# Dense expert gates: one-hots made 512 columns wide on VectorE, even steps gated there in one instruction

## The chip, the cores and the metric

The kernel runs on one core of a Trainium2 chip. The metric is the device time of one execution in microseconds (us); lower is better. The work of a core is done by TensorE (matmuls, PE in the profile; its weight loads are PEld), VectorE (DVE), ScalarE (ACT), GpSimd (POOL) and the queue that issues the transfers (SP).

## The reference

The reference is a transformer with two blocks on 512 tokens of width 1024, everything in float32. What matters here is the feed-forward part of the first block, in which each token chooses among 128 x 128 experts by two keys:

```python
def peer_ffn(xn, w_query, sub_keys, expert_down, expert_up):
    ...
        top_s, top_i = lax.top_k(s, PEER_TOPK)
        cand_i = (top_i[:, :, 0, :, None] * N_KEYS + top_i[:, :, 1, None, :]).reshape(...)
        best_s, pos = lax.top_k(cand_s, PEER_TOPK)
        eid = jnp.take_along_axis(cand_i, pos, axis=-1)
        gate = jax.nn.softmax(best_s, axis=-1)
        u = jnp.take(expert_down, eid, axis=0)
        act = jax.nn.gelu(jnp.einsum('thkd,td->thk', u, xb).astype(jnp.float32), approximate=False)
        v = jnp.take(expert_up, eid, axis=0)
        return jnp.einsum('thk,thkd->td', (gate * act).astype(v.dtype), v)
    ...
```

With 8 heads and 16 picks per head each token has 128 picks. A pick is a first key, a second key and a gate.

## The kernel before

The kernel does not gather experts. It computes all 16384 of them for all tokens with dense matmuls and multiplies the activations by a dense matrix of gates, which is zero for experts that a token did not choose. The change lies in the stage that builds this dense matrix, `gates_dram`; it stands between the choice of the picks and the feed-forward loops.

**What a step computes.** The tile `picks_t` holds on its 128 partitions the 128 picks and along its columns the 512 tokens, in three rows: first key (0), second key (1) and gate (2). For a token, `hot1` is the 128 x 128 one-hot matrix of the first keys (pick by key) and `hot2` that of the second keys, multiplied by the gate of the pick. One matmul hot1^T x hot2 (L1213) sums over the picks and gives the token's 128 x 128 gates. A step has four tokens (QUAD), so 4 x 128 = 512 columns, and the stage has 128 steps. `hot1` and `hot2` have four buffers each (HOTS).

**The engines in this stage.**
- VectorE makes the one-hots in a loop of 32 turns with 4 steps each (L1171). For every step it waits until TensorE has finished the matmuls of the step four before, which frees the buffer (`dense_ready`, L1173), and makes `hot1` for the four tokens in one instruction of 512 columns, a comparison of a constant row of numbers (`iota`) with the keys, both broadcast (L1168, TENSOR_TENSOR). In odd steps `hot2` is made by the same kind of instruction, without the gate. In even steps `hot2` is made by four instructions of 128 columns, one per token, which compare with the key and multiply by the gate in one go (L1180, TENSOR_SCALAR); the last one signals `hot2_ready`.
- GpSimd multiplies the odd steps' `hot2` by the gates, in place, in one instruction of 512 columns (L1193), and signals `hot2_gated`. It also splits the weights: `lo_step` (L132 to L137) subtracts the rounded weights from the raw ones, 1024 columns, once for each unit of eight steps. It stands in GpSimd's program behind the gate of the unit's first odd step and ahead of that of its second, and waits for ScalarE's rounded weights.
- TensorE multiplies each step's one-hots (L1213; each of the four fp32 matmuls shows as two in the profile), and behind that one chunk of three 512-column matmuls of an unrelated product, the experts' down products that are computed ahead (`multiply_chunk`, L144 to L146). It waits for `hot1_ready`, for `hot2_ready` or `hot2_gated`, and for the PSUM bank of the step two before (`dense_copied`). Its loop has 4 turns of 4 units of 8 steps.
- ScalarE copies each step's gates from PSUM into `gates_stage` (L1233) and once per unit rounds the weights (L129) and copies the unit's product (L956).
- The SP queue loads weights, stores products and, every 16 steps, stores a half of `gates_stage`.

Behind the 128 steps there are four more units of the down product (`ups.product`, L160 in the trace), and then the feed-forward loops begin. The order of this work is set by the engines' programs and semaphores alone.

The lines as the profile numbers them:

Of the kernel before, what the change touches and what calls it, by code (L numbers as in the profile page):

```python
# [9 lines left out]
ALU = mybir.AluOpType  # L10
# [3 lines left out]
P = 128  # L14
T = 512
# [149 lines left out]
def build_program(nc, aps, out_t, stop=99):  # L165
# [7 lines left out]
    with ctx:  # L173
# [7 lines left out]
        def sb(name, shape, dt=F32, c=None):  # L181
            name = fresh(name)
            return (c or ctx).enter_context(nc.sbuf_tensor(name, shape, dt))

        def sig(name):
            return Signal(ctx, nc, name)
# [358 lines left out]
        with nc.Block() as block:  # L545
            @block.gpsimd
            def _(pool):
                nc.gpsimd.memset(ones[:], 1.0).then_inc(ones_set.sem, 1)
                nc.gpsimd.memset(eps_ap[:], EPS).then_inc(ones_set.sem, 1)
# [361 lines left out]
        picks_t = sb("picks_t", [P, 3, T], F32, peer_stack)  # L911
        iota = sb("iota", [P, P], F32, peer_stack)
# [62 lines left out]
        with peer_local, nc.Block() as block:  # L975
# [14 lines left out]
            hot = sb("place_one_hot", [P, 2, PICKS, TOPK], F32, local)  # L990
# [151 lines left out]


        hot1_ready, hot2_ready, dense_ready, dense_copied = (sig(n) for n in ("first_one_hots_ready", "gated_one_hots_ready", "dense_gates_ready", "dense_gates_copied"))
        hot2_raw, hot2_gated = sig("odd_second_one_hots_ready"), sig("odd_second_one_hots_gated")
        gates_stored = [sig(f"gates_stored{k}") for k in range(2)]
        ups_loaded = sig("up_group_loaded")
        group = sb("up_group", [P, C, T], F32, peer_stack)
        QUAD = 4
        HOTS = 4  # L1150
        GSTEPS = GT // QUAD
        LOOP_TOKENS = 2 * GT
        LOOP_STEPS = LOOP_TOKENS // QUAD
# [4 lines left out]
        with ExitStack() as local, nc.Block() as block:  # L1158
            hot1 = [sb("hot1", [P, QUAD, P], F32, local) for _ in range(HOTS)]
            hot2 = [sb("hot2", [P, QUAD, P], F32, local) for _ in range(HOTS)]  # L1160
# [3 lines left out]

            @block.vector
            def _(dve):
                def one_hots(hot, r, i, k):
                    return nc.vector.tensor_tensor(hot[:, :, :], iota[:, :].unsqueeze(1).to_broadcast([P, QUAD, P]),  # L1168
                                                   picks_t[:, r, bass.ds(i * (HOTS * QUAD) + k * QUAD, QUAD)].unsqueeze(2).to_broadcast([P, QUAD, P]),
                                                   ALU.is_equal)  # L1170
                with dve.Fori(0, T // QUAD // HOTS) as i:  # L1171
                    for k in range(HOTS):
                        dve.wait_ge(dense_ready.sem, i * HOTS + (k + 1))  # L1173
                        one_hots(hot1[k], 0, i, k).then_inc(hot1_ready.sem, 1)
                        if k % 2:
                            one_hots(hot2[k], 1, i, k).then_inc(hot2_raw.sem, 1)
                            continue
                        for t in range(QUAD):
                            token = i * (HOTS * QUAD) + (k * QUAD + t)
                            ins = nc.vector.tensor_scalar(hot2[k][:, t, :], iota[:, :], picks_t[:, 1, bass.ds(token, 1)], picks_t[:, 2, bass.ds(token, 1)],  # L1180
                                                          ALU.is_equal, ALU.mult)
                        ins.then_inc(hot2_ready.sem, 1)

            @block.gpsimd
            def _(pool):
# [1192 lines left out]
```

## Time and profile before

| | |
|---|---|
| median of 3 runs | 3469.89 us (3468.11 to 3470.27) |
| span of the profiled execution, first to last instruction | 3468.2 us |
| median of the runs less that span | 1.7 us |
| mean granted TensorE clock over the span | 0.948 |
| the stage with the change, by the first and last of its one-hots | 743.1 to 1002.9 us |

The profiled execution has no time of its own beside its span; the 1.7 us are what the runs have around it. Reading it: busy time is the time in which an engine had an instruction under way, waits inside an instruction's record included. The time of an instruction runs from its start to its last write, and the next one of the same engine can start before that. TensorE is busy for most of the span, VectorE for half of it; which of them ends last differs from stage to stage, so the stage's own rows decide.

### The profile page before, as it was taken

The page shows a single profiled execution, that of the slowest core. Times are in us where ns is not written, and L with a number is a line of the kernel's source. Part 1 is how long each engine was busy: PE and PEld are TensorE (multiplying, and loading weights), DVE is VectorE, ACT ScalarE, POOL GpSimd, SP SyncE. Part 2 cuts the span into 40 slices and gives each one's busy share as a digit, 9 for nine tenths or more (in the row PEclk, how much of TensorE's full clock was granted, in tenths as well). Part 3 has the DMA queues.
Part 4 walks back from the last instruction along what each step waited for, and adds up shares of the span by engine and source line. Part 5 has one row for each costly group of instructions (what it writes and reads, how often), then busy time and mean ns, then how long its engine had stood idle before and what let it go on. Part 6 is the DMA issues. An engine that isn't in the chain of part 4 may idle for free. (4 is left out here: it accounts for less than half of the span.)

```text
span 3468.2 us, 40822 instructions
## 1 busy us (share of the span) xinstructions
PE 3209.6 (93%) x14684; PEld 2506.8 (72%) x14684; DVE 1800.2 (52%) x3019; ACT 1083.1 (31%) x1540; POOL 490.7 (14%) x296
## 2 busy tenths in 40 slices
PE   8868999988889999999999999979898899989998
PEld 6622778876677888788888886658776778668886
DVE  4452449979955555444444445543224445444444
ACT  3152322233334334222222224231113233442223
POOL 0100005544442222000000000223220000000000
PEclk9985999999999999999999999979789999999999
DMA  4200224435455554333333332200002223122222
GB/s 140 70 0 11 101 74 137 137 116 199 184 194 211 180 180 167 106 118 121 118 118 117 119 117 93 67 9 1 1 1 85 85 88 130 38 82 95 92 95 73
DMA packets 105603, 352.93 MB, mean 102 GB/s; under 512 B 10241, under 2 KB 11137, under 8 KB 103970
## 3 DMA queue, kind: packets, MB, share of 16 engines
q1 hardware_dynamic: 105506, 351.65, 30.0%
q8 instruction: 59, 0.97, 0.1%
q14 instruction: 38, 0.31, 0.0%
HBM read 299.18 MB, written 52.43 MB: 101 GB/s over the span
## 5 line engine op out<-in xcount | busy, mean ns | idle before, releaser
L129 ACT ACTIVATE weights_hi<-weights_raw 128x1024 fp32r<-128x1024 f32 x459 | 478.2, 1052 | 774.3 <-PE psum L146 371.0
L160 PE MATMUL psum<-act_hi,weights_hi 128*128 128x512 f32 x1368 | 546.8, 400 | 31.8 <-DVE act_lo L348 15.6
L137 DVE TENSOR_TENSOR weights_lo<-weights_raw,weights_hi 128x1024 fp32r<-128x1024 f32 x399 | 502.4, 1267 | 88.0 <-ACT weights_hi L129 86.8
L160 PE MATMUL psum<-act_lo,weights_hi 128*128 128x512 f32 x1368 | 544.2, 398 | 0.0
L160 PE MATMUL psum<-act_hi,weights_lo 128*128 128x512 f32 x1368 | 543.7, 397 | 0.0
L146 PE MATMUL psum<-inner_hi,weights_hi 128*128 128x512 f32 x1280 | 506.4, 396 | 2.1 <-DVE inner_lo L1491 2.1
L146 PE MATMUL psum<-inner_hi,weights_lo 128*128 128x512 f32 x1280 | 505.6, 395 | 0.0
L146 PE MATMUL psum<-inner_lo,weights_hi 128*128 128x512 f32 x1280 | 505.6, 395 | 0.0
L160 PEld LDWEIGHTS psum<-act_hi,weights_hi 128*128 128x128 f32 x1368 | 259.2, 189 | 101.3 <-issue 36.3
L160 PEld LDWEIGHTS psum<-act_hi,weights_lo 128*128 128x128 f32 x1368 | 259.3, 190 | 63.1
L160 PEld LDWEIGHTS psum<-act_lo,weights_hi 128*128 128x128 f32 x1368 | 259.4, 190 | 62.2 <-issue 0.5
L146 PEld LDWEIGHTS psum<-inner_hi,weights_hi 128*128 128x128 f32 x1280 | 239.9, 187 | 63.8 <-DVE inner_lo L1491 4.2
L146 PEld LDWEIGHTS psum<-inner_hi,weights_lo 128*128 128x128 f32 x1280 | 239.9, 187 | 58.8
L146 PEld LDWEIGHTS psum<-inner_lo,weights_hi 128*128 128x128 f32 x1280 | 239.9, 187 | 58.4
L1373 DVE TENSOR_TENSOR x<-x,psum 128x512 f32<-128x512 f32 x96 | 65.9, 686 | 312.1 <-PE psum L146 312.1
L137 POOL TENSOR_TENSOR weights_lo<-weights_raw,weights_hi 128x1024 fp32r<-128x1024 f32 x60 | 150.3, 2507 | 451.1 <-ACT weights_hi L129 450.0
L1213 PEld LDWEIGHTS psum<-hot 128*128 128x128 f32 x1024 | 128.8, 192 | 79.5 <-DVE hot L1180 28.9
L1213 PE MATMUL psum<-hot 128*128 128x128 f32 x1024 | 142.4, 282 | 42.4 <-DVE hot L1180 21.7
L1352 DVE TENSOR_TENSOR inner_activated<-psum,rstd 128x512 f32<-128x512 f32 x96 | 66.4, 691 | 215.5 <-PE psum L160 215.5
L1328 ACT ACTIVATE inner_activated<-inner_activated 128x512 f32<-128x512 f32 x96 | 60.9, 635 | 310.4 <-DVE inner_activated L1352 310.4
L1180 DVE TENSOR_SCALAR hot<-iota,picks_t 128x128 f32<-128x128 f32 x256 | 149.8, 644 | 0.0
L160 PE MATMUL psum<-mlp_act_hi,weights_hi 128*128 128x512 f32 x320 | 128.5, 402 | 6.1 <-PEq L390 3.3
(351 smaller groups left out, 4628.1 us busy)
## 6 DMA issues: line engine op xcount, KB each, us to landing
weights_raw<-in_u_experts SPq DMA_DIRECT2D x256, 512.0 KB, 3.6
gates_dram<-gates_stage SPq DMA_DIRECT2D x8, 4096.0 KB, 12.2
gates_of_group<-gates_dram SPq DMA_DIRECT2D x16, 2048.0 KB, 11.3
weights_raw<-in_u_mlp SPq DMA_DIRECT2D x64, 512.0 KB, 3.5
ups_dram<-up_products SPq DMA_DIRECT2D x64, 256.0 KB, 2.2
up_group<-ups_dram SPq DMA_DIRECT2D x8, 2048.0 KB, 8.9
weights_raw<-in_u_in SPq DMA_DIRECT2D x24, 512.0 KB, 3.6
weights_raw<-in_u_merge SPq DMA_DIRECT2D x24, 512.0 KB, 3.6
```

Of the source, the lines that this page charges most:

```text
L129: self.nc.scalar.activation(self.hi[slot][:, :, :], self.raw[:, slot, :].rearrange("p (c n) -> p c n", c=C), ACT.Copy).then_inc(self.hi_re ...
L137: eng.tensor_tensor(self.lo[slot][:, :, :], self.raw[:, slot, :].rearrange("p (c n) -> p c n", c=C), self.hi[slot][:, :, :].bitcast(F32), ...
L146: mm = self.nc.tensor.matmul(out, w[slot][:, c, :], a[:, c, :], start=c == 0 and n == 0, stop=c == C - 1 and n == 2)
L160: mm = self.nc.tensor.matmul(out, w[slot][:, c, :], a[:, j, 0:tokens], start=first and n == 1, stop=last and n == 3 * len(chunks))
L1180: ins = nc.vector.tensor_scalar(hot2[k][:, t, :], iota[:, :], picks_t[:, 1, bass.ds(token, 1)], picks_t[:, 2, bass.ds(token, 1)], ALU.is_e ...
L1213: mm = nc.tensor.matmul(psum[:, k, t * P:(t + 1) * P], hot1[c % HOTS][:, t, :], hot2[c % HOTS][:, t, :], start=True, stop=True)
L1328: nc.scalar.activation(raw_act[:, k % 2, :], raw_act[:, k % 2, :], function).then_inc(activated.sem, 1)
L1352: nc.vector.tensor_tensor(raw_act[:, k % 2, :], psum[:, k % RING, :], rstd[:], ALU.mult).then_inc(read.sem, 1)
L1373: nc.vector.tensor_tensor(x[:, d, :], x[:, d, :], psum[:, 4 + d % RING, :], ALU.add).then_inc(out_free.sem, 1)
```

## The change

In the stage of the dense gates VectorE's program is written anew, with a new semaphore `hot2_own`. The loop has 4 turns of 32 steps. Each step has a 512-wide `hot1` and a 512-wide `hot2` without the gate, for even and odd steps alike. The even step's `hot2` is multiplied by the gates on VectorE, in place, by one 512-wide instruction, which stands behind the two one-hots of the following odd step. The odd step's `hot2` is gated on GpSimd as before. The programs of the other engines are the same.

```diff
         hot1_ready, hot2_ready, dense_ready, dense_copied = (sig(n) for n in ("first_one_hots_ready", "gated_one_hots_ready", "dense_gates_ready", "dense_gates_copied"))
+        hot2_own = sig("even_second_one_hots_ready")
         hot2_raw, hot2_gated = sig("odd_second_one_hots_ready"), sig("odd_second_one_hots_gated")
...
-                def one_hots(hot, r, i, k):
+                def one_hots(hot, r, i, n):
                     return nc.vector.tensor_tensor(hot[:, :, :], iota[:, :].unsqueeze(1).to_broadcast([P, QUAD, P]),
-                                                   picks_t[:, r, bass.ds(i * (HOTS * QUAD) + k * QUAD, QUAD)].unsqueeze(2).to_broadcast([P, QUAD, P]),
+                                                   picks_t[:, r, bass.ds(i * LOOP_TOKENS + n * QUAD, QUAD)].unsqueeze(2).to_broadcast([P, QUAD, P]),
                                                    ALU.is_equal)
-                with dve.Fori(0, T // QUAD // HOTS) as i:
-                    for k in range(HOTS):
-                        dve.wait_ge(dense_ready.sem, i * HOTS + (k + 1))
-                        one_hots(hot1[k], 0, i, k).then_inc(hot1_ready.sem, 1)
-                        if k % 2:
-                            one_hots(hot2[k], 1, i, k).then_inc(hot2_raw.sem, 1)
-                            continue
-                        for t in range(QUAD):
-                            token = i * (HOTS * QUAD) + (k * QUAD + t)
-                            ins = nc.vector.tensor_scalar(hot2[k][:, t, :], iota[:, :], picks_t[:, 1, bass.ds(token, 1)], picks_t[:, 2, bass.ds(token, 1)],
-                                                          ALU.is_equal, ALU.mult)
-                        ins.then_inc(hot2_ready.sem, 1)
+
+                def gate_own(i, n):
+                    dve.wait_ge(hot2_own.sem, i * (LOOP_STEPS // 2) + (n // 2 + 1))
+                    hot = hot2[n % HOTS]
+                    nc.vector.tensor_tensor(hot[:, :, :], hot[:, :, :],
+                                            picks_t[:, 2, bass.ds(i * LOOP_TOKENS + n * QUAD, QUAD)].unsqueeze(2).to_broadcast([P, QUAD, P]),
+                                            ALU.mult).then_inc(hot2_ready.sem, 1)
+                with dve.Fori(0, T // LOOP_TOKENS) as i:
+                    for n in range(LOOP_STEPS):
+                        dve.wait_ge(dense_ready.sem, i * LOOP_STEPS + (n + 1))
+                        one_hots(hot1[n % HOTS], 0, i, n).then_inc(hot1_ready.sem, 1)
+                        if n % 2:
+                            one_hots(hot2[n % HOTS], 1, i, n).then_inc(hot2_raw.sem, 1)
+                            gate_own(i, n - 1)
+                        else:
+                            one_hots(hot2[n % HOTS], 1, i, n).then_inc(hot2_own.sem, 1)
```

## Rows read from the trace of the kernel before

**Rows 1.** The page: span, and busy time of each engine with its share.

```profile
span 3468.2 us, 40822 instructions
PE 3209.6 (93%) x14684; PEld 2506.8 (72%) x14684; DVE 1800.2 (52%) x3019; ACT 1083.1 (31%) x1540; POOL 490.7 (14%) x296
```

**Rows 2.** Busy time of each engine in the stage's stretch.

```profile
core 0: us, PE busy (x) PEld busy (x) DVE busy (x) ACT busy (x) POOL busy (x), PEclk, DMA share, GB/s
743.00:1003.00 260.00, 220.74 (x1385) 178.84 (x1386) 259.88 (x448) 97.63 (x157) 122.03 (x79) 0.99 0.45 169
```

**Rows 3.** Groups by line, 740 to 1030 us: busy us, mean ns, idle before.

```profile
L1180 DVE TENSOR_SCALAR hot<-iota,picks_t 128x128 f32<-128x128 f32 x256 | 149.8, 644 | 0.0
...
L1168 DVE TENSOR_TENSOR hot<-iota,picks_t 128x512 f32<-128x512 f32 x192 | 120.6, 679 | 13.0 <-PEq L1202 13.0
```

**Rows 4.** By line, whole span: duration ns min/median/max, first and last start us.

```profile
L1168 DVE TENSOR_TENSOR hot<-iota,picks_t x192: 673/679/691, 743.1 to 1002.9; 128x512 f32<-128x512 f32 x192
...
L1180 DVE TENSOR_SCALAR hot<-iota,picks_t x256: 331/336/2484, 743.7 to 1002.0; 128x128 f32<-128x128 f32 x128
```

**Rows 5.** Timeline of VectorE, one pair of steps: start us, us, engine and line.

```profile
822.81 1.88 DVE L1168 TENSOR_TENSOR hot<-iota,picks_t 128x512 f32<-128x512 f32 x3
...
824.62 1.06 DVE L1180 TENSOR_SCALAR hot<-iota,picks_t 128x128 f32<-128x128 f32 x1
...
825.60 0.59 DVE L1180 TENSOR_SCALAR hot<-iota,picks_t 128x128 f32<-128x128 f32 x2
...
826.37 0.68 DVE L1168 TENSOR_TENSOR hot<-iota,picks_t 128x512 f32<-128x512 f32 x1
```

**Rows 6.** Timeline of GpSimd: a split, a gate in mid-stage, the last gate.

```profile
812.81 2.37 POOL L137 TENSOR_TENSOR weights_lo<-weights_raw,weights_hi 128x1024 fp32r<-128x1024 f32 x1
...
824.27 1.33 POOL L1193 TENSOR_TENSOR hot<-hot,picks_t 128x512 f32<-128x512 f32 x1 [2.23 <-DVE hot L1168]
...
1003.75 1.04 POOL L1193 TENSOR_TENSOR hot<-hot,picks_t 128x512 f32<-128x512 f32 x1 [2.23 <-DVE hot L1168]
```

**Rows 7.** Other stages: wide VectorE instructions beside GpSimd, by line and timeline.

```profile
L1124 DVE TENSOR_TENSOR place_one_hot<-iota,best_places_f x8: 2291/3392/4502, 540.6 to 713.4; 128x2048 f32<-128x2048 f32 x8
...
540.62 6.71 DVE L1124 TENSOR_TENSOR place_one_hot<-iota,best_places_f 128x2048 f32<-128x2048 f32 x2
...
542.68 2.49 POOL L137 TENSOR_TENSOR weights_lo<-weights_raw,weights_hi 128x1024 fp32r<-128x1024 f32 x1 [3.19 <-ACT weights_hi L129]
...
L137 DVE TENSOR_TENSOR weights_lo<-weights_raw,weights_hi x399: 1208/1218/2068, 8.4 to 3437.8; 128x1024 fp32r<-128x1024 f32 x200
...
1085.13 2.54 POOL L1440 TENSOR_TENSOR up_group<-up_group,rstd 128x512 f32<-128x512 f32 x2
...
1086.71 2.05 DVE L137 TENSOR_TENSOR weights_lo<-weights_raw,weights_hi 128x1024 fp32r<-128x1024 f32 x1 [7.26 <-ACT weights_hi L129]
```

**Rows 8.** Timeline of TensorE's steps, a unit's start with ScalarE, the last step.

```profile
802.21 1.13 PE L1213 MATMUL psum<-hot 128*128 128x128 f32 x8 [0.89 <-issue]
...
803.87 1.06 PE L1213 MATMUL psum<-hot 128*128 128x128 f32 x8
...
810.99 1.06 PE L1213 MATMUL psum<-hot 128*128 128x128 f32 x8
...
811.68 1.05 ACT L129 ACTIVATE weights_hi<-weights_raw 128x1024 fp32r<-128x1024 f32 x1
...
1004.89 1.13 PE L1213 MATMUL psum<-hot 128*128 128x128 f32 x8
```

## The prediction

> **What bounds the kernel now.** The page comes first: TensorE is busy for 93% of the span and VectorE for 52% [rows 1], so a change on VectorE is worth something only in a stage where VectorE ends last. The change touches one stage, the one that builds the dense gates, so I read the busy times of that stretch next. From 743 to 1003 us VectorE is busy for 259.88 of 260 us, TensorE for 220.74, ScalarE for 97.63 and GpSimd for 122.03, at a granted clock of 0.99 [rows 2]. VectorE has no gap: the stage lasts as long as its instruction stream. The table by line says what fills it [rows 3]: 256 narrow gated one-hots of L1180 with a mean of 644 ns, and 192 wide one-hots of L1168 with a mean of 679 ns. Their spreads differ [rows 4]: L1168 never leaves 673 to 691 ns, while L1180 has a median of 336 ns and a maximum of 2484, so its records sum to 256 x 0.644 = 164.9 us, of which 256 x 0.336 = 86.0 are work and 78.9 are stalls. The reader should ask what it stands still for.
>
> The timeline of one pair of steps answers [rows 5, 6]. VectorE issues three wide instructions (822.81 to 824.62, so 0.603 us each), then the first narrow one, whose successor starts 0.98 us later (824.62 to 825.60), then three at 0.257 us each (825.60 to 826.37 is 0.77). Meanwhile GpSimd starts its gating instruction of the odd step at 824.27 and ends it at 825.60. Alone, at the end of the stage, it takes 1.04 us; here it takes 1.33. So it first waits some 0.29 us for the wide instruction that VectorE is running, and then VectorE's next instruction waits 0.98 - 0.257 = 0.72 us for GpSimd. **The two engines exclude each other.** The same holds for the split of the weights on GpSimd, 2.37 us at 812.81, once per unit of eight steps [rows 6]; it causes the L1180 maximum.
>
> Check against the whole stage: 64 pairs x (1.81 + 4 x 0.257 = 2.84) = 181.8 us, 63 exposed gates x 0.72 = 45.4 us. VectorE runs from 743.1 to the last L1168 at 1002.9, which occupies it for 0.6: 260.4 us [rows 4]. What is left, 33.2 us, is 16 splits at 2.08 us each; and 45.4 + 33.2 = 78.6 is the 78.9 of stalls above. The stage is explained: VectorE's work plus GpSimd's time in the shared resource.
>
> **The change, part by part.** (1) Removed: 256 narrow instructions, 4 x 0.257 = 1.03 us per pair. (2) Added: for an even step one wide one-hot, of the same form as L1168, and one wide multiplication in place, of the same shape and type. I price both at 0.603, since L1168 has a spread of 18 ns over 192 instructions. The multiplication itself does not occur on VectorE in this shape with both inputs in SBUF; its form does on GpSimd (L1193). Together 1.21 us. So VectorE's own work goes from 2.84 to 5 x 0.603 = 3.015 us per pair: +0.175 us, or +11.2 us over 64 pairs. Wider is not cheaper here: a narrow instruction covers 128 columns in 0.257 us, four of them 512 columns in 1.03, and the fused compare-and-multiply needs one pass where the wide form needs two.
>
> (3) What stands behind GpSimd. The instruction that follows the odd one-hot is now the multiplication instead of the next step's first one-hot; GpSimd asks about 0.25 us into it, as now, waits until it ends, and then the next wide one-hot waits, where now a narrow instruction waits. Do wide ones wait at all? In the dense stage none is ever caught by GpSimd. The nearest rows are the two wide one-hots of the stage before, L1124, which compare a broadcast iota with broadcast values in the same way: 2.29 us at least and 4.50 at most; the pair of them at 540.62 lasts 6.71 us beside a split at 542.68 [rows 7]. So they wait too. How long? The second of them must have begun at 547.33 - 2.29 = 545.04, which is 0.13 us before the split's end at 545.17. The subtraction L137 at 1086.71 takes 2.05 us instead of the median 1.22, so it began at 1087.54, again 0.13 before GpSimd's end at 1087.67 [rows 7]. A narrow L1180 goes on 0.26 us before that end (824.62 + 1.06 - 0.34 = 825.34 against 825.60) [rows 5, 6]. So a wide instruction is let go 0.12 us later: a gate costs 0.72 + 0.12 = 0.84 us, 63 x 0.12 = +7.6 us, and a split 2.08 + 0.12 = 2.20 us, 16 x 0.12 = +1.9 us. Lower bound: nothing more than now, 0.72 and 2.08. Upper bound: the wide instruction waits to the end of GpSimd's record, +0.26 instead of +0.12. I take 0.12 because two different lines give the same number.
>
> The Trainium skill, "SBUF — State Buffer", section "SBUF: two separate sides", calls the pair of ports that VectorE and GpSimd share an exclusive lock, held for the whole instruction, and counts VectorE instructions with two SBUF inputs among those that take it. That speaks against this change; the traces agree on the exclusion but not quite on "whole", since VectorE goes on 0.13 us before the record's end. By its wording the sum would be the upper bound, about 3502 us.
>
> (4) The new wait on VectorE for its own one-hots: between the even second one-hot and its multiplication lie two wide instructions, 1.2 us, and a wide one is complete after 0.68 us, so it costs nothing. Queued behind it are only VectorE's own instructions. If those two did not lie between, it would cost the 0.08 us by which a record outlasts its slot. (5) The loop has 4 turns of 32 steps instead of 32 turns of 4. The present turn costs nothing visible (the slot at a turn is the same 0.6 us), so I count zero; fewer turns cannot save what is not there. (6) TensorE gets the even step later, after the fifth wide instruction. It needs 1.66 us per step (802.21 to 803.87) [rows 8], 3.32 per pair, under VectorE's 3.86 with the gate; that it waits at another place costs only at the end: now the last odd step starts at 1004.89, 1.4 us after VectorE's end, and then it starts one even step, 1.66, plus some 0.15 after it: +0.4 us. No DMA is added or moved; GpSimd and the SP queue keep their instructions, and the loads ahead only get more time.
>
> **Sum.** 64 x 3.015 = 193.0, 63 x 0.84 = 52.9, 16 x 2.20 = 35.2: 281.1 us against 260.4, +20.7, and 0.4 at the end: +21.1 us. All of it lies on the path that ends the stage, and everything behind the stage starts when it ends. The profiled span of 3468.2 becomes 3489.3; the median of the runs lies 1.7 above the span, so I forecast **3491 us**. With the lower bounds the stage takes 271.7 us (+11.7 with the end, 3482 us), with the upper ones 292.1 (+32.1, 3502 us).
>
> **Rivals.** *No exclusion for wide instructions: faster.* If a wide VectorE instruction ran beside GpSimd, VectorE would need 4 x 3.015 = 12.06 us per unit and TensorE would set the pace, 8 x 1.66 = 13.28. VectorE and GpSimd would run ahead, and GpSimd would stand at the split until ScalarE has the unit's rounded weights: the unit starts at 810.99, ScalarE's 811.68 + 1.05 is 812.73, and the split starts at 812.81 [rows 6, 8]. Split and gate end at +5.25, where TensorE wants that gate at +4.98: some 0.35 us lost. 13.65 against 16.28 us per unit is -42 us, 3428 us. It decides if a wide instruction's record beside GpSimd stays at 0.68. The Trainium skill, "Advanced Engine Details and Errata", section "Mode Summary", names only instructions in a two-port mode as ones that block GpSimd; by that rule this would happen. Against it: L1193 takes 1.33 us instead of 1.04 behind L1168, and L1124 doubles beside a split. Chance 0.07.
>
> *GpSimd starves: slower still.* If VectorE's back-to-back wide instructions never let GpSimd in, it would come to its turn only when VectorE stops at the ring of four buffers, for some 2.4 us (gate 1.04, TensorE's matmuls 0.9, latencies) every two pairs: 3.015 + 1.2 + 0.6 (splits) = 4.8 us per pair, 307 us, about 3516 us. Against it: at 542.68 the split asks between two wide instructions and the second has to wait [rows 7]. Chance 0.05.
>
> *In between.* Something of GpSimd's time is covered after all, for instance because splits and gates run back to back behind one wait: half of the splits' 35 us would take the sum back to about 3473 us, within 0.2% of the time before. Nothing in the rows shows it; VectorE has no gap that could cover it. Chance 0.08, most of it within 0.2%, the rest below.
>
> **How the numbers follow.** The forecast has 0.80, with its bounds from 3482 to 3502. A measurement of this kernel tells 0.2%, 6.9 us, from no change; even the lower bound is above that. Slower: 0.80 + 0.05 = 0.85. Within: 0.06. Faster: 0.07 + 0.02 = 0.09. The range, 3480 to 3502, is the forecast's own, widened by 2 us below for the spread of the runs; it leaves out the other cases, 0.20 together.
>
> **What would show it.** In the changed profile: L1180's narrow group gone; 320 wide VectorE instructions in the stage, four kinds out of five at 0.68 us, and the one behind each gate (the next even step's first one-hot) at about 1.52, those behind a split at about 2.88; GpSimd's gate still at 1.33; VectorE still without a gap for about 281 us; TensorE's busy time unchanged, its idle time up by 20 us. Wrong if the wide instructions beside GpSimd stay at 0.68, if VectorE waits for TensorE within the stage, or if the multiplication takes another time than 0.60.

## The result and the profile after

The changed kernel takes 3491.17 us (median of 4 runs, 3489.32 to 3492.44) against 3470.08 before: a ratio of 1.0059, 95% interval 1.0045 to 1.0073. It is slower by 21 us; the forecast was 3491. That the two agree within 1 us is partly luck, since the runs of one kernel spread over 3 us and the terms were known less closely than that.

First the page of the changed kernel: its span, and the busy time of each engine. They answer to [rows 1].

```profile
span 3490.3 us, 40574 instructions
PE 3217.2 (92%) x14684; PEld 2521.8 (72%) x14684; DVE 1822.0 (52%) x2891; ACT 1083.8 (31%) x1540; POOL 494.8 (14%) x296
```

The shares hardly move. The next two views ask where the 22.1 us of span are. Busy time of each engine in the stage's stretch, and below it the groups by line (busy us, mean ns, idle before) from 740 to 1050 us; they answer to [rows 2, 3].

```profile
core 0: us, PE busy (x) PEld busy (x) DVE busy (x) ACT busy (x) POOL busy (x), PEclk, DMA share, GB/s
744.00:1024.00 280.00, 227.29 (x1385) 193.23 (x1386) 279.77 (x319) 98.12 (x157) 125.96 (x79) 0.94 0.41 157
```

```profile
L1169 DVE TENSOR_TENSOR hot<-iota,picks_t 128x512 f32<-128x512 f32 x256 | 247.0, 1022 | 13.0 <-PEq L1207 13.0
L1218 PE MATMUL psum<-hot 128*128 128x128 f32 x1024 | 149.4, 292 | 56.1 <-DVE hot L1176 55.7
...
L1198 POOL TENSOR_TENSOR hot<-hot,picks_t 128x512 f32<-128x512 f32 x64 | 84.7, 1323 | 151.0 <-DVE hot L1169 151.0
...
L1176 DVE TENSOR_TENSOR hot<-hot,picks_t 128x512 f32<-128x512 f32 x64 | 43.4, 678 | 0.0
```

VectorE still has no gap, now for 20 us longer. The wide one-hots (L1169, L1168 before) had a mean of 679 ns and now have 1022. They do not do more work each; they stand still. 256 x (1.022 - 0.679) = 87.8 us of stalls, where the forecast has 63 x 0.84 + 16 x 2.20 = 88.1. The even step's multiplication (L1176) takes what was assumed, 678 ns. TensorE, whose idle time grows from 39.3 us of its stretch to 52.7, waits for exactly that multiplication. The spread by line (min/median/max ns, first and last start us) and the timeline of one pair show who carries the stalls; they answer to [rows 4 to 6].

```profile
L1169 DVE TENSOR_TENSOR hot<-iota,picks_t x256: 675/679/2872, 744.2 to 1023.6; 128x512 f32<-128x512 f32 x128
```

```profile
823.03 0.68 DVE L1176 TENSOR_TENSOR hot<-hot,picks_t 128x512 f32<-128x512 f32 x1
...
826.88 0.68 DVE L1176 TENSOR_TENSOR hot<-hot,picks_t 128x512 f32<-128x512 f32 x1
827.48 3.33 DVE L1169 TENSOR_TENSOR hot<-iota,picks_t 128x512 f32<-128x512 f32 x4
830.73 0.68 DVE L1176 TENSOR_TENSOR hot<-hot,picks_t 128x512 f32<-128x512 f32 x1
831.34 1.52 DVE L1169 TENSOR_TENSOR hot<-iota,picks_t 128x512 f32<-128x512 f32 x1
```

```profile
819.25 2.70 POOL L137 TENSOR_TENSOR weights_lo<-weights_raw,weights_hi 128x1024 fp32r<-128x1024 f32 x1 [0.67 <-ACT weights_hi L129]
823.28 1.32 POOL L1198 TENSOR_TENSOR hot<-hot,picks_t 128x512 f32<-128x512 f32 x1 [1.33 <-DVE hot L1169]
827.13 1.33 POOL L1198 TENSOR_TENSOR hot<-hot,picks_t 128x512 f32<-128x512 f32 x1 [2.53 <-DVE hot L1169]
830.99 1.33 POOL L1198 TENSOR_TENSOR hot<-hot,picks_t 128x512 f32<-128x512 f32 x1 [2.53 <-DVE hot L1169]
```

From one multiplication to the next it is 3.85 us (826.88 to 830.73), against 3.56 for a pair before. The one-hot behind the multiplication has a record of 1.52 us (831.34) instead of 0.68: it waits 0.84 us for GpSimd's gate, which started at 830.99.

Below, "the stage" is the time from TensorE's first to its last one-hot matmul in the profile, because the rest of the kernel scatters by a few us from one profile to the next. It is 1005.7 - 744.9 = 260.8 us before and 1027.4 - 747.4 = 280.0 after. Dividing by 16 gives the time of a unit of eight steps: 16.30 and 17.50. VectorE's first one-hot comes 1.1 us later than before (744.2 against 743.1), which the change has no part in; TensorE's first step another 1.4, since the even step is ready only behind the fifth wide instruction. Counted from VectorE's first one-hot the stage grows from 262.6 to 283.2, by 20.6 us; the remaining 1.5 of 22.1 lie outside it: the 1.1 by which VectorE starts later, and scatter.

### The profile page after: what moved, and what is told of

Read it like the earlier page. It is cut to its first block and busy times, and to the rows that moved or that the text cites. A ratio compares the mean times of both kernels' runs of the same rounds, so it can differ in the third digit from the quotient of the medians.

```text
span 3490.3 us, 40574 instructions
## 1 busy us (share of the span) xinstructions
PE 3217.2 (92%) x14684; PEld 2521.8 (72%) x14684; DVE 1822.0 (52%) x2891; ACT 1083.8 (31%) x1540; POOL 494.8 (14%) x296
## 5 line engine op out<-in xcount | busy, mean ns | idle before, releaser
L1169 DVE TENSOR_TENSOR hot<-iota,picks_t 128x512 f32<-128x512 f32 x256 | 247.0, 1022 | 13.0 <-PEq L1207 13.0
L1218 PEld LDWEIGHTS psum<-hot 128*128 128x128 f32 x1024 | 139.9, 203 | 85.0 <-DVE hot L1176 77.1
L1218 PE MATMUL psum<-hot 128*128 128x128 f32 x1024 | 149.4, 292 | 56.1 <-DVE hot L1176 55.7
L1357 DVE TENSOR_TENSOR inner_activated<-psum,rstd 128x512 f32<-128x512 f32 x96 | 66.4, 692 | 214.6 <-PE psum L160 214.6
## 6 DMA issues: line engine op xcount, KB each, us to landing
gates_of_group<-gates_dram SPq DMA_DIRECT2D x16, 2048.0 KB, 11.7
```

The costliest lines, as they stand in the source:

```text
L1218: mm = nc.tensor.matmul(psum[:, k, t * P:(t + 1) * P], hot1[c % HOTS][:, t, :], hot2[c % HOTS][:, t, :], start=True, stop=True)
L1357: nc.vector.tensor_tensor(raw_act[:, k % 2, :], psum[:, k % RING, :], rstd[:], ALU.mult).then_inc(read.sem, 1)
```

## The experiments

**What is in question.** My theory: VectorE instructions with two SBUF inputs and GpSimd's instructions exclude each other, so the stage costs the sum of VectorE's slots and of GpSimd's records. Rivals: wide instructions are not stopped, and the 21 us are only the second pass over the data; the new loop costs something; the even step comes late for TensorE. Twelve kernels tell these apart. All changes are inside the stage.

**The loop alone** (even steps narrow as before, the loop of 4 turns of 32 steps):

```diff
-                            one_hots(hot2[n % HOTS], 1, i, n).then_inc(hot2_own.sem, 1)
+                            for t in range(QUAD):
+                                ins = nc.vector.tensor_scalar(hot2[n % HOTS][:, t, :], iota[:, :], ..., ALU.is_equal, ALU.mult)
+                            ins.then_inc(hot2_ready.sem, 1)
```

> The kernel before with the new loop alone: 4 turns of 32 steps on VectorE, even steps still made by four narrow compare-and-multiply instructions. My theory gives the loop's form no part in it: the time of the kernel before, 3470 us, within 2 us. Rival, the longer unrolled loop costs something (fetching of instructions, register work in front of the instructions): 3 us or more slower, and the wide instructions that replace the narrow ones cost less than I say.

3469.57 us, ratio 0.9999 (0.999 to 1.0009), stage 260.8 us as before. The loop plays no part.

**One gate left out at a time.** First GpSimd's, then VectorE's.

```diff
-                            nc.gpsimd.tensor_tensor(hot[:, :, :], hot[:, :, :], picks_t[:, 2, ...]..., ALU.mult).then_inc(hot2_gated.sem, 1)
...
-                            one_hots(hot2[n % HOTS], 1, i, n).then_inc(hot2_raw.sem, 1)
+                            one_hots(hot2[n % HOTS], 1, i, n).then_inc(hot2_gated.sem, 1)
```

> The changed kernel with GpSimd's gates of the odd steps left out (the odd steps' second one-hots stay without their gates). Exclusion theory: a gate on GpSimd costs VectorE 0.84 us although VectorE does not execute it. Without it a unit of eight steps takes 4 x 3.015 + 2.17 (split) = 14.2 us instead of 17.6, so the stage shrinks by 54 us, to about 3437 us. Rival, no exclusion for wide instructions (the 21 us come from VectorE's second pass alone): the gate runs beside VectorE, and leaving it out changes nothing, 3491 us.

3440.95 us, ratio 0.9918 (0.9901 to 0.9934); 14.3 us per unit. Instructions that VectorE does not execute, GpSimd's 64 gates, cost the kernel 50 us. VectorE's stalls, (805 - 678) ns x 256 + (713 - 678) ns x 64 = 34.8 us, are the 16 splits at 2.17 us that the theory leaves.

```diff
-                            gate_own(i, n - 1)
...
-                            one_hots(hot2[n % HOTS], 1, i, n).then_inc(hot2_own.sem, 1)
+                            one_hots(hot2[n % HOTS], 1, i, n).then_inc(hot2_ready.sem, 1)
```

> The changed kernel with VectorE's gates of the even steps left out (the even steps' second one-hots stay without their gates). Exclusion theory: the multiplication costs its own slot of 0.603 us and no more, GpSimd's gate then asks within the next step's first one-hot and stops the one behind it: 4 x (2.41 + 0.84) + 2.17 = 15.2 us per unit, 38.5 us less than the changed kernel, about 3453 us. Rival, the even step is late for TensorE and that sets the time: TensorE would get more than the slot back, and the time would fall by more than 45 us, towards TensorE's own 13.3 us per unit, 3422 us.

3451.67 us, ratio 0.9954 (0.9938 to 0.9971); 15.2 us per unit. The multiplication costs its slot and nothing else: 17.5 - 15.2 = 2.3 us for four of them, 0.57 each. So of the two gates of a pair the one that VectorE runs costs it less than the one that GpSimd runs.

**All gates on VectorE, wide, then narrow.** In both kernels GpSimd's gates are left out as above.

```diff
                             gate_own(i, n - 1)
+                            gate_own(i, n, hot2_raw, hot2_gated)
```

> The changed kernel with the odd steps' multiplication on VectorE as well, wide; GpSimd keeps only the splits. Exclusion theory: GpSimd's gate costs VectorE 0.84 us, VectorE's own one 0.603, so taking the work back from GpSimd makes VectorE faster: 4 x 3.62 + 2.17 = 16.65 us per unit, about 15 us under the changed kernel, 3476 us. Rival, no exclusion: 0.603 us more per pair on the engine that sets the time, +38 us, 3530 us.

3475.11 us, ratio 1.0017 (1.0008 to 1.0027). The time is the forecast one, but the profile shows that it comes about in another way; see below.

> The other direction: all second one-hots, odd ones too, made and gated on VectorE by four narrow instructions, GpSimd keeps only the splits (new loop of 32 steps). Exclusion theory: 4 x (1.21 + 8 x 0.257) + 2.08 = 15.1 us per unit against 16.28 before: -18 us, 3452 us. Rival, no exclusion: VectorE has 3.26 us of work per pair instead of 2.84, so it would be 27 us slower than before, 3497 us.

3451.15 us, ratio 0.9947 (0.9931 to 0.9964); 15.1 us per unit. VectorE executes 0.42 us more of its own work per pair than before, and the kernel gets 19 us faster: GpSimd's help had cost more than it took off.

**The splits on VectorE too**, also those of the four units behind the steps, so that GpSimd is idle in the stage:

```diff
+                        if n % C == C - 2:
+                            weights.lo_step(nc.vector, i, n // C + weights.AHEAD, LOOP_UNITS)
```

> As the kernel with all gates narrow on VectorE, and the splits on VectorE too (1024 columns, a slot of 1.14 us, from the same instruction in other stages), so that GpSimd does nothing in this stage. Exclusion theory: a split on GpSimd costs VectorE 2.1 us, on VectorE 1.14: 4 x 3.26 + 1.14 = 14.2 us per unit, -33 us against before, 3437 us. Rival, no exclusion: 1.14 us more per unit on VectorE than with the splits on GpSimd, 18 us slower than that kernel.

3432.87 us, ratio 0.9895 (0.9878 to 0.9911); 14.2 us per unit, as expected; the median is 4 us under the forecast, and 3 of the 37 us against the kernel before lie outside the stage (226.5 us against 260.8). With the kernel before it this is the same result twice: an instruction taken from GpSimd and given to VectorE shortens the time that VectorE determines. The kernel with all gates wide became faster too, but not by this path alone.

**The exclusion taken away, the work left where it is.** All of the changed kernel's instructions stay on their engines; each wide VectorE instruction reads one input from PSUM.

```diff
+                keys_psum, gates_psum = psum[:, 2, 0:P], psum[:, 3, :]
+                nc.vector.tensor_copy(keys_psum, iota[:, :]).then_inc(in_psum.sem, 1)
+                nc.vector.tensor_copy(gates_psum, picks_t[:, 2, :]).then_inc(in_psum.sem, 1)
+                dve.wait_ge(in_psum.sem, 2)
...
-                    return nc.vector.tensor_tensor(hot[:, :, :], iota[:, :].unsqueeze(1)...
+                    return nc.vector.tensor_tensor(hot[:, :, :], keys_psum.unsqueeze(1)...
...
-                                            picks_t[:, 2, bass.ds(i * LOOP_TOKENS + n * QUAD, QUAD)].unsqueeze(2)...
+                                            gates_psum[:, bass.ds(i * LOOP_TOKENS + n * QUAD, QUAD)].unsqueeze(2)...
```

> The changed kernel with the same instructions on the same engines, but one input of every wide VectorE instruction of the stage read from PSUM (the row of numbers, and the gates), copied there once at the start. In other stages the additions with a PSUM input keep 0.67 to 0.69 us beside GpSimd. If the exclusion is about the second SBUF input, it is gone: VectorE needs 4 x 3.05 = 12.2 us per unit, TensorE sets the time at 13.3 plus some 0.35 behind the split: 13.65 us per unit, -63 us against the changed kernel, 3428 us. Rival, GpSimd and VectorE exclude each other whatever VectorE reads: no change, 3491 us or a little more for PSUM reads.

3423.25 us, ratio 0.9867 (0.985 to 0.9883). By line in this kernel (min/median/max ns):

```profile
L1175 DVE TENSOR_TENSOR hot<-psum,picks_t x256: 679/682/693, 744.4 to 956.8; 128x512 f32<-128x512 f32 x128
...
L1204 POOL TENSOR_TENSOR hot<-hot,picks_t x64: 1033/1040/1045, 747.1 to 957.6; 128x512 f32<-128x512 f32 x64
```

Neither engine waits for the other any more: 693 ns at most instead of 2872 on VectorE, 1.04 us instead of 1.33 in all 64 gates of GpSimd. This is the direct evidence that the exclusion hangs on the second SBUF input: apart from the two copies into PSUM at the start of the stage nothing else differs. A unit takes 13.4 us, and TensorE sets the time but for one wait:

```profile
819.01 1.05 PE L1224 MATMUL psum<-hot 128*128 128x128 f32 x8
821.19 1.13 PE L1224 MATMUL psum<-hot 128*128 128x128 f32 x8 [0.43 <-DVE hot L1175]
822.86 1.05 PE L1224 MATMUL psum<-hot 128*128 128x128 f32 x8
```

```profile
817.72 2.37 POOL L137 TENSOR_TENSOR weights_lo<-weights_raw,weights_hi 128x1024 fp32r<-128x1024 f32 x1 [2.97 <-ACT weights_hi L129]
820.06 2.03 POOL L1204 TENSOR_TENSOR hot<-hot,picks_t 128x512 f32<-128x512 f32 x2
```

GpSimd stood for 2.97 us at the split, and the gate behind it, from 820.06 to about 821.1, lets TensorE's step start only at 821.19, 2.18 us behind the last one instead of 1.59. (The profile writes the wait down to VectorE; but VectorE is ahead and waits for free buffers itself, and moving the split ends the wait.) The next kernel moves the split one gate further back:

```diff
-                            if n == u * C // 2 + 1:
+                            if n == u * C // 2 + 2:
```

> As the kernel with PSUM operands, with the split one gate later in GpSimd's program (behind the unit's second gate). If TensorE waits for the second gate behind the split, this wait (0.35 us, 16 times) goes: 13.3 us per unit, 5.6 us less, 3422 us. If nothing waits there, the time stays.

3416.77 us, ratio 0.9844 (0.9827 to 0.986). In its waits from 760 to 950 us TensorE no longer appears; the stage is 205.3 us, 9.3 less than with the split in its old place. The wait was therefore worth 0.59 us per unit (2.18 - 1.59, and 16 x 0.59 = 9.4), not 0.35; that the median fell by only 6.5 is not accounted for, apart from scatter outside the stage. It is the fastest version here, 52 us under the kernel before and 74 under the changed one.

**Only the row of numbers in PSUM.**

> The changed kernel with only the row of numbers in PSUM; the even step's multiplication keeps its two SBUF inputs. If an instruction excludes GpSimd exactly when it has two SBUF inputs, only the multiplication does: GpSimd's gate asks within it and still takes 1.33 us, but the first one-hot behind it keeps 0.68 instead of 1.52; a split can stop one multiplication per unit by up to 2.2 us, which VectorE's lead over TensorE covers. TensorE sets the time as with all operands in PSUM, 3423 us, within 5 us. Rival, the exclusion is taken instruction by instruction whatever is read: 3491 us.

3431.65 us, ratio 0.9892 (0.9875 to 0.9908): outside the 5 us that I allowed. The mechanism is there. Its lines:

```profile
L1203 POOL TENSOR_TENSOR hot<-hot,picks_t x64: 1032/1322/1496, 747.7 to 965.4; 128x512 f32<-128x512 f32 x64
...
L1174 DVE TENSOR_TENSOR hot<-psum,picks_t x256: 673/681/692, 745.0 to 964.6; 128x512 f32<-128x512 f32 x128
...
L1181 DVE TENSOR_TENSOR hot<-hot,picks_t x64: 678/682/1461, 747.4 to 965.2; 128x512 f32<-128x512 f32 x64
```

The 256 instructions with one SBUF input are never stopped (692 ns), the 64 with two are (1461 at most), and GpSimd's gates wait for them again (1.32 us). What I had left out is that GpSimd, not VectorE, is late at the fourth step of each unit, whose gate stands behind the split. There its gate now waits up to 0.45 us for the multiplication, once a unit, 16 x 0.45 = 7.2 us of the 8.4; the stage is 221.8 us against 214.6, 7.2 longer.

**The kernel before with its numbers in PSUM**, narrow instructions included:

```diff
-                            ins = nc.vector.tensor_scalar(hot2[k][:, t, :], iota[:, :], ...
+                            ins = nc.vector.tensor_scalar(hot2[k][:, t, :], keys_psum, ...
```

> The kernel before with the row of numbers in PSUM for wide and narrow one-hots, everything else as it was. If exclusion by the second SBUF access is the whole matter, it is gone for both forms, and the change's own question, narrow or wide, loses its meaning: VectorE needs 3 x 0.61 + 4 x 0.26 to 0.33, some 3.0 us per pair, under TensorE's 3.2, and the time is that of the changed kernel with PSUM operands, 3423 us, within 5 us. Rival, the narrow form keeps excluding GpSimd (its speed comes from both ports): the gates and splits still stop it, and the time stays above 3450 us.

3421.39 us, ratio 0.986 (0.9844 to 0.9877). The narrow form is freed too; its records, 0.40 us instead of 0.34, are longer, which costs nothing under TensorE's pace. With the exclusion gone, wide and narrow differ by 2 us, which is within the spread of the runs, where they had differed by 21.

**The multiplication straight behind its one-hot.**

```diff
-                            gate_own(i, n - 1)
...
                             one_hots(hot2[n % HOTS], 1, i, n).then_inc(hot2_own.sem, 1)
+                            gate_own(i, n)
```

> The changed kernel with the even step's multiplication straight behind its one-hot, so that VectorE waits for the write of its own last instruction. My step (4) prices that wait at the 0.08 us by which a record outlasts its slot, perhaps 0.15 with the semaphore: +5 to +10 us over 64 pairs, 3496 to 3501 us. Rival, the place of the multiplication matters because TensorE gets the even step 1.2 us earlier: no slower or faster than the changed kernel, 3491 us or less.

3498.59 us, ratio 1.0085 (1.0069 to 1.0102): within what was expected, but by luck: the stage grew by 11.7 us, to 291.7, and the rest of this profile is 4.3 us shorter than in the changed kernel, which is no more than its scatter. The timeline:

```profile
843.75 3.33 DVE L1169 TENSOR_TENSOR hot<-iota,picks_t 128x512 f32<-128x512 f32 x4
847.22 0.69 DVE L1176 TENSOR_TENSOR hot<-hot,picks_t 128x512 f32<-128x512 f32 x1
847.83 3.33 DVE L1169 TENSOR_TENSOR hot<-iota,picks_t 128x512 f32<-128x512 f32 x4
```

From 843.75 to 847.83 a pair takes 4.08 us, 0.23 more than in the changed kernel: that is the price of waiting for one's own last write, not 0.08. (64 x 0.23 is 14.7; a split now stops the multiplication, which waits for its one-hot anyway, and so takes some of it back: its record is 2.64 us at most, where a stopped one-hot of the changed kernel has 2.87.) That TensorE gets the even step earlier made nothing faster: the rival fell.

## Why the prediction was right, point by point

- *VectorE's stream sets the stage, and the engines exclude each other*: shown. Removing the exclusion alone takes away 68 us, work and engines unchanged.
- *(2), two wide slots for four narrow ones, +0.175 us per pair*: the multiplication has 678 ns, as assumed.
- *(3), wide instructions are stopped for 0.84 us by a gate and 2.20 by a split*: the records are 1.52 and 2.87 at most, less 0.68 is 0.84 and 2.19. The 0.12 us by which a wide instruction is let go later than a narrow one, taken from two other stages, holds here.
- *(4)*: no wait in the changed kernel, as said. The price that it would have without the two instructions between was mis-sized: 0.23 instead of 0.08 us.
- *(5), the loop costs nothing*: shown.
- *(6), TensorE needs 1.66 us per step*: too much. Unhindered it needs 1.59 (the median in the fastest version, and the distance of the step at 819.01 in the PSUM kernel from the one before); 1.66 holds the restart behind a short wait, as from 821.19 to 822.86. In the sum it stood only in the 0.4 us at the end, where 0.07 does not matter. In the rival it did: that would have been 12.7 + 0.6 per unit and not 13.65. This is the larger part of why the kernel with PSUM operands and the one with the split moved came out some 5 us faster than expected.
- *TensorE's busy time unchanged, its idle time up by 20 us*: this sign did not hold. In the stretches of the stage its busy time rose from 220.74 to 227.29 us and its idle time by 13.4. Its clock fell for some 3 us at a time; the last part of the next section shows it. The sum does not use it, since TensorE is not the bound.
- *The rival without exclusion*: fallen, with the rule of the Trainium skill, "Advanced Engine Details and Errata", section "Mode Summary", that names two-port modes alone: a plain fp32 instruction with two SBUF inputs stops GpSimd as well. That two SBUF inputs are enough, as the Trainium skill has it in "SBUF — State Buffer", section "SBUF: two separate sides", is what the PSUM kernels confirm.
- *The rival in which GpSimd starves*: right to reject for this kernel, but on too little evidence, one row. It is real elsewhere, as the next section shows.

## What the runs showed that I had not expected

**GpSimd can be kept out altogether.** In the kernel with all gates wide on VectorE its splits have these records; the first of these lines is the group by line, the others are the timeline of GpSimd and of VectorE:

```profile
L137 POOL TENSOR_TENSOR weights_lo<-weights_raw,weights_hi x16: 2339/2365/34662, 745.2 to 1003.0; 128x1024 fp32r<-128x1024 f32 x16
```

```profile
815.70 34.66 POOL L137 TENSOR_TENSOR weights_lo<-weights_raw,weights_hi 128x1024 fp32r<-128x1024 f32 x1 [10.82 <-ACT weights_hi L129]
```

```profile
796.75 1.28 DVE L1169 TENSOR_TENSOR hot<-iota,picks_t 128x512 f32<-128x512 f32 x2
803.79 2.24 DVE L1169 TENSOR_TENSOR hot<-iota,picks_t 128x512 f32<-128x512 f32 x2 [5.75 <-PE psum L1214]
```

A split of 2.4 us takes 34.66: GpSimd waits for 32 us while VectorE issues wide instructions at 0.60 us without a gap. It gets in only when TensorE, out of weights, has stopped freeing buffers and VectorE runs dry. VectorE's lines show this for the split before, which asked at 765.63: two instructions at 796.75, and the next at 803.79. For the split at 815.70, which ends at 850.36, the same happens 50 us later: the last two instructions start at 846.89, the next at 853.92. TensorE lost 32.3 us in all to this (five waits for the split weights). The expected 3476 us and the measured 3475 agree by chance: VectorE was not stopped by the splits (14.45 us of its own work per unit), and once in three units everything stood for some 7 us. In the kernel without GpSimd's gates five splits starve too, with records of 19.12 to 22.37 us; there VectorE gets ahead of TensorE and stops at the ring of four buffers sooner, and TensorE waits for no weights.

The changed kernel has the same wide instructions back to back, and there GpSimd never waited over 0.52 us. In the profiles the difference is how long VectorE has run without a stop: requests up to four instructions behind its last stop or gap were all let in at the end of the instruction under way (some 240 gates and splits, counted by their start times, in the kernels whose VectorE instructions are all wide with two SBUF inputs), and the ten that came ten or more instructions behind it all starved. In the changed kernel every gate makes such a stop, so the next one is let in.

The row has to be of wide instructions alone. In the kernel with all gates narrow VectorE runs without a gap just as long, up to some 50 instructions, and no split starves:

```profile
L137 POOL TENSOR_TENSOR weights_lo<-weights_raw,weights_hi x16: 2337/2446/3001, 746.9 to 979.7; 128x1024 fp32r<-128x1024 f32 x16
```

All 16 got in within 0.7 us, and each time the instruction that was stopped was a narrow one, as in the kernel before. The last kernel tests what one instruction of another kind does in the row of wide ones:

```diff
-                        one_hots(hot1[n % HOTS], 0, i, n).then_inc(hot1_ready.sem, 1)
+                        one_hots(hot1[n % HOTS], 0, i, n, None if n % 2 else keys_psum).then_inc(hot1_ready.sem, 1)
```

> The kernel with all gates wide on VectorE, with one of the six wide instructions of a pair (the even step's first one-hot) reading the row of numbers from PSUM. In the profile of the kernel without this, GpSimd's split stood for some 32 us while VectorE issued wide instructions without a gap, and got in only when VectorE stopped. If it is the unbroken row of instructions with two SBUF inputs that keeps GpSimd out, one instruction in six without a second SBUF input lets it in: no split waits longer than a pair (3.6 us), VectorE then stands for about 2.2 - 0.6 = 1.6 us once per unit, 4 x 3.61 + 1.6 = 16.05 us per unit, about 25 us under the changed kernel, 3466 us. Rival, GpSimd is let in only when VectorE has nothing to run: the splits still wait 30 us and more, TensorE stops for the weights once per three units, 3475 us.

3463.83 us, ratio 0.9985 (0.9975 to 0.9994). A split there, on GpSimd and on VectorE:

```profile
860.61 4.82 POOL L137 TENSOR_TENSOR weights_lo<-weights_raw,weights_hi 128x1024 fp32r<-128x1024 f32 x1 [11.20 <-ACT weights_hi L129]
```

```profile
863.11 0.68 DVE L1174 TENSOR_TENSOR hot<-psum,picks_t 128x512 f32<-128x512 f32 x1
863.72 3.46 DVE L1174 TENSOR_TENSOR hot<-iota,picks_t 128x512 f32<-128x512 f32 x3
```

The split asks at 860.61, passes four instructions' ends in vain, and gets in with the one that reads PSUM, at 863.11; it ends 2.32 us later, at 865.43. The instruction behind is stopped for 3.46 - 1.88 = 1.58 us. No split takes over 4.90 us, and TensorE waits for no weights. So one instruction with a single SBUF input is enough to let GpSimd in. Why a row of wide instructions with a recent stop lets it in between two of them, and an older one not, is not settled.

**TensorE's clock dips in the changed kernel.** Busy times and granted clock (PEclk) in three stretches of it:

```profile
786.00:806.00 20.00, 13.80 (x88) 11.34 (x88) 20.00 (x24) 6.27 (x10) 8.66 (x7) 1.00 0.61 224
806.00:826.00 20.00, 17.10 (x99) 14.94 (x100) 20.00 (x24) 6.82 (x11) 9.00 (x6) 0.88 0.34 145
826.00:846.00 20.00, 17.27 (x100) 15.19 (x100) 20.00 (x24) 6.49 (x11) 9.22 (x6) 0.87 0.42 144
```

Before, the clock is 1.00 throughout from 765 us. Now TensorE stands for 2.57 us once per unit, and in some units (not all) the clock then drops. TensorE's timeline shows where:

```profile
806.17 1.16 PE L1218 MATMUL psum<-hot 128*128 128x128 f32 x8 [2.57 <-DVE hot L1176]
...
808.18 1.91 PE L1218 MATMUL psum<-hot 128*128 128x128 f32 x8
...
811.06 1.05 PE L1218 MATMUL psum<-hot 128*128 128x128 f32 x8
```

Eight matmuls take 1.91 us at 808.18 and 1.05 again at 811.06: some 3 us at the 1.2 GHz level of its two. It costs nothing here, since TensorE has to wait for VectorE anyway; where TensorE sets the time, the 0.86 us by which these eight matmuls are longer would lie on the path.

## What to carry to other kernels

Before work is moved between VectorE and GpSimd, count the records of both as one queue wherever VectorE's instructions have two SBUF inputs (or are the narrow compare-and-multiply kind): here a gate cost VectorE 0.84 us on GpSimd and 0.60 on itself. One input in PSUM removes the exclusion and was worth 48 us to the kernel before and 68 to the changed one; between wide and narrow there are 21 us with the exclusion and 2 without. And do not run VectorE without a gap on wide instructions with two SBUF inputs beside GpSimd work that TensorE needs: it may get in only when VectorE runs dry.
